# Two-block transformer kernel: last values, latent values and latent norms move into the steps of the first attention loop

### What is the reference?

```python
# differential attention, 4 heads: two softmax maps, a = p0 - lam * p1
o_a = rmsnorm(a @ v, subln_g) * (1 - lam_init)
# latent attention, 4 heads, on the latent c (256 wide)
q_lat = rmsnorm(einsum('blhd,hdc->blhc', qb, b_w_uk), b_q_norm)
s = einsum(q_lat, c) * B_SCALE + bias, only selected keys
o_b = einsum(softmax(s) @ c, b_w_uv)       # the kernel takes c @ b_w_uv first ("vlat")
h = h + concatenate([o_a, o_b]) @ w_out
```

### Which lines change?

The four spreads of the latent queries' norms, their eight scalings by VectorE, the last projection unit and the latent values leave the place ahead of the loop and are done inside its steps 0 to 7 (`beside_first`, `latent_scale`). To make banks free for them, a unit's turn and value product share one bank (columns 0 to 383 and 384 to 511), so a turn now waits for the saved output of the unit two before. The latent scores go to banks 6 and 7. The norm of the differential heads starts one step earlier, and the first half of the output product is cut into four parts of eight calls, in steps 15 to 18.

```diff
@@ -506,23 +506,23 @@
         SEG_A = seg([unit_a(i, h) for i in range(2) for h in range(AH)])
         SEG_B = seg([unit_b(i, h) for i in range(2) for h in range(BH)])
         SEG_1 = (SEG_A[0], SEG_B[1])
-        SUBLN = SEG_B[0] + 1
+        SUBLN = SEG_B[0]
         HEADS_ROOT, SUBLN_ROOT = 3, 4
         LAT_ROOT = [7, 9]
         SPREADS1 = 1 + 2 * AH + BH
         SPREAD_USED = [2] + [3 + n for n in range(2 * AH)] + [12 + 2 * h for h in range(BH)]
 
         def spread_bank(n):
-            return bank[4 + n % 3]
+            return bank[4 + n % 3] if n < 9 else bank[6][:, T2 * (n % 2):T2 * (n % 2) + T2]
 
         def score_bank(u, g, m):
-            return bank[4 + g % 2] if u["kind"] == "m" else bank[2 * (g % 2) + m]
+            return {"a": bank[2 * (g % 2) + m], "b": bank[6 + g % 2], "m": bank[4 + g % 2]}[u["kind"]]
 
         def turn_bank(u, g):
             return bank[6 + g % 2] if u["kind"] == "m" else bank[4 + g % 2]
 
         def o_cols(u):
-            return 256 if u["kind"] == "m" else 0
+            return 256 if u["kind"] == "m" else 384
 
         SEG_M = [seg([unit_m(i, h) for i in range(2) for h in range(MH)]) for l in range(LAYERS)]
 
@@ -919,7 +919,7 @@
                 u = units_all[g]
                 act.wait_ge(S("o_ready"), g + 1)
                 b, M, nq = u["base"], u["M"], u["nq"]
-                src = bank[6 + g % 2][b:b + M, o_cols(u):o_cols(u) + nq]
+                src = turn_bank(u, g)[b:b + M, o_cols(u):o_cols(u) + nq]
                 if u["kind"] == "a":
                     link(copy(u["out"], src, ACT.Copy))
                     copy(sq[:, u["h"], P * u["i"]:P * u["i"] + nq], src, ACT.Square).then_inc(S("o_saved"), 1)
@@ -1023,13 +1023,13 @@
             save(23, lambda: value_copy(va[:, 1, 256:512], bank[3][:, 0:256], 1))
 
             def save_last(g):
-                if g == 0:
+                if g == 2:
                     save(24, lambda: copy(va[0:16, 2, :], bank[7][0:16, :], ACT.Copy, scale=lamb[0:16, 0:1]))
-                if g == 1:
-                    for t, b in ((0, 6), (2, 5), (1, 7)):
-                        nq = TOKENS1[t][1]
-                        act.wait_ge(S("vlat_ready"), 2 if t == 2 else 1 if t == 0 else 3)
-                        copy(vlat[0:nq, t, :], bank[b][0:nq, :], ACT.Copy).then_inc(S("vlat_saved"), 1)
+                if g in (3, 5, 7):
+                    t = (g - 3) // 2
+                    nq = TOKENS1[t][1]
+                    act.wait_ge(S("vlat_ready"), t + 1)
+                    copy(vlat[0:nq, t, :], bank[6 if t == 0 else 7][0:nq, :], ACT.Copy).then_inc(S("vlat_saved"), 1)
 
             def subln_root(g):
                 if g == SUBLN:
@@ -1311,7 +1311,7 @@
                 u = units_all[g]
                 pe.wait_ge(S("probs_ready"), g + 1)
                 if g >= 2:
-                    pe.wait_ge(S("o_saved" if u["kind"] == "m" else "aT_saved"), g - 1)
+                    pe.wait_ge(S("o_saved"), g - 1)
                 nq = u["nq"]
                 for k, nk in key_tiles(u):
                     ins = nc.tensor.transpose(turn_bank(u, g)[0:nk, nq * k:nq * k + nq],
@@ -1327,7 +1327,7 @@
                 kts = key_tiles(u)
                 for v in u["v"]:
                     for k, nk in kts:
-                        ins = mm(bank[6 + g % 2][b:b + M, o_cols(u):o_cols(u) + nq], v(k, nk), u["aT"][0:nk, g % 2, nq * k:nq * k + nq],
+                        ins = mm(turn_bank(u, g)[b:b + M, o_cols(u):o_cols(u) + nq], v(k, nk), u["aT"][0:nk, g % 2, nq * k:nq * k + nq],
                                  start=(k == 0), stop=(k == len(kts) - 1))
                 ins.then_inc(S("o_ready"), 1)
 
@@ -1369,7 +1369,7 @@
                           skip_group_check=True)
 
             def spread_row(n, mat, rows, T):
-                if n >= 3:
+                if 3 <= n < 9:
                     pe.wait_ge(S("spread_used"), SPREAD_USED[n - 3])
                 mm(spread_bank(n)[:, 0:T], row_mat[rows:rows + 32, P * mat:P * mat + P], rstd[rows:rows + 32, 0, 0:T],
                    start=True, stop=True).then_inc(S("spread_ready"), 1)
@@ -1509,39 +1509,60 @@
             pe.wait_ge(S("spread_used"), SPREAD_USED[4])
             first_saved(pe, 23)
             scores(1)
-            for h in range(BH):
-                spread_latent(h)
-            q0, nq = TOKENS1[2]
-            both_halves = lambda j, k: ring_r[:, j:j + 2, 256 * k:256 * k + 256]
-            j_lo = slot_of[A_IN1 + 10]
-            for k in range(KT):
-                ins = split_mm(bank[7][0:nq, :], hg_hi[:, k, q0:q0 + nq], hg_lo[:, k, q0:q0 + nq],
-                               both_halves(4, k), both_halves(j_lo, k), k == 0, k == KT - 1)
-            ins.then_inc(S("proj_ready"), 1)
-            pe.wait_ge(S("spread_used"), SPREAD_USED[11])
-            pe.wait_ge(S("wu_loaded"), 32)
-            for t, b in ((0, 6), (2, 5), (1, 7)):
+            def last_unit(k0, k1):
+
+                q0, nq = TOKENS1[2]
+                both_halves = lambda j, k: ring_r[:, j:j + 2, 256 * k:256 * k + 256]
+                j_lo = slot_of[A_IN1 + 10]
+                for k in range(k0, k1):
+                    ins = split_mm(bank[7][0:nq, :], hg_hi[:, k, q0:q0 + nq], hg_lo[:, k, q0:q0 + nq],
+                                   both_halves(4, k), both_halves(j_lo, k), k == 0, k == KT - 1)
+                if k1 == KT:
+                    ins.then_inc(S("proj_ready"), 1)
+
+            def latent_values(t, b):
                 q0, nq = TOKENS1[t]
-                if t == 1:
-                    first_saved(pe, U1 - 1)
                 for c in range(2):
                     ins = mm(bank[b][0:nq, :], uT[:, 12 + c, q0:q0 + nq], w_uv[:, c, :], start=(c == 0), stop=(c == 1))
                 ins.then_inc(S("vlat_ready"), 1)
-            pe.wait_ge(S("spread_used"), SPREAD_USED[12])
+
+            def beside_first(g):
+                if g == 0:
+                    last_unit(0, 4)
+                if g == 1:
+                    last_unit(4, KT)
+                if g == 2:
+                    pe.wait_ge(S("spread_used"), SPREAD_USED[8])
+                    latent_values(0, 6)
+                if g == 4:
+                    first_saved(pe, 24)
+                    latent_values(1, 7)
+                    pe.wait_ge(S("vlat_saved"), 1)
+                    spread_latent(0)
+                    spread_latent(1)
+                if g == 6:
+                    pe.wait_ge(S("vlat_saved"), 2)
+                    latent_values(2, 7)
+                    pe.wait_ge(S("spread_used"), SPREAD_USED[10])
+                    spread_latent(2)
+                    spread_latent(3)
 
             def scores_1(g):
                 if g in (2, 3):
                     pe.wait_ge(S("spread_used"), SPREAD_USED[2 + 2 * g])
+                if g == SEG_B[0]:
+                    pe.wait_ge(S("spread_used"), SPREAD_USED[12])
+                    pe.wait_ge(S("vlat_saved"), 3)
                 if g >= 2:
                     scores(g)
 
             def turn_1(g):
-                if g == 1:
-                    pe.wait_ge(S("vlat_saved"), 3)
+                if g == 0:
+                    pe.wait_ge(S("spread_used"), SPREAD_USED[8])
                 turn(g)
 
             def pv_1(g):
-                if g == 0:
+                if g == AH:
                     first_saved(pe, U1 - 1)
                 pv(g)
 
@@ -1559,12 +1580,31 @@
                            ).then_inc(S("subln_psum"), 1)
 
             def first_heads(g):
-                if g == SEG_1[1] - 1:
-                    pe.wait_ge(S("scores_taken"), SEG_1[1])
+                n0 = 8 * (g - SEG_1[1] + 1)
+                if n0 < 0:
+                    return
+                if n0 == 0:
+                    pe.wait_ge(S("scores_taken"), SEG_A[1])
                     pe.wait_ge(S("subln_done"), AH)
-                    down(A_OUT1, 0, 2, lambda k: mixT[:, k, 0:T2], lambda k: [])
-
-            steps(SEG_1, (scores_1, 0), (first_heads, 1), (turn_1, 2), (pv_1, 3), (subln, 3))
+                for n in range(n0, n0 + 8):
+                    c, f, d = n // 16, n // 8 % 2, n % 8
+                    if n % 16 == 0:
+                        loaded(pe, A_OUT1 + c)
+                    ins = mm(y_half(d), down_view(A_OUT1 + c)[:, f, P * d:P * d + P], mixT[:, 2 * c + f, 0:T2],
+                             start=n < 8 and d % 2 == 0, stop=False, skip_group_check=True)
+                    if n % 16 == 15:
+                        ins.then_inc(S("down_used"), 1)
+
+            for g in range(SEG_1[1] + 3):
+                if g < SEG_1[1]:
+                    scores_1(g)
+                beside_first(g)
+                if 2 <= g < SEG_1[1] + 2:
+                    turn_1(g - 2)
+                if g >= 3:
+                    pv_1(g - 3)
+                    subln(g - 3)
+                first_heads(g)
             down(A_OUT1, 2, 4, lambda k: obT[:, k - AH, 0:T2], lambda k: [("o_saved", SEG_B[0] + k + 1)])
             ffn(1, A_FFN2, 2)
```

(10 more changed lines are left out.)

### What does the profiler show before the change?

One profiled execution on the slowest core, in us unless ns is written; L12 is line 12 of the kernel. 1 busy time (PEld: TensorE's weight loads), 2 busy tenths in 40 slices (PEclk: granted clock), 3 DMA queues, 4 the chain that ended last, 5 costly groups with the idle time before them and its releaser, 6 DMA issues.

```text
span 1241.4 us, 18712 instructions
## 1 busy us (share of the span) xinstructions
PE 1144.2 (92%) x7870; PEld 876.2 (71%) x7870; DVE 518.6 (42%) x986; ACT 428.1 (34%) x764; POOL 40.8 (3%) x46
## 2 busy tenths in 40 slices
PE   8999999999999999999999899777699988997775
PEld 7999999987578999999887655333178665443321
DVE  5665546795534666554763310010057521110001
ACT  5433345443544443344454311110045541110001
POOL 0000000110010000000400000000021000000000
PEclk9999999999889999999999899888899998998887
DMA  9745442651304555553574599999987746999995
GB/s 368 293 170 172 172 166 102 223 176 69 136 4 185 185 184 190 181 193 137 193 292 193 191 423 421 422 422 422 423 323 299 289 177 270 421 422 422 422 422 223
DMA packets 45914, 322.73 MB, mean 260 GB/s; under 512 B 5384, under 2 KB 5640, under 8 KB 7808
## 3 DMA queue, kind: packets, MB, share of 16 engines
q1 hardware_dynamic: 44304, 314.71, 64.4%
q0 software_dynamic: 688, 3.69, 0.9%
q10 hardware_dynamic: 832, 3.05, 0.7%
HBM read 320.36 MB, written 3.16 MB: 261 GB/s over the span
## 4 chain that ended last, share of the span: by engine, by line
PE 74%; DMA 18%; DVE 5%; ACT 2%; issue 1%; SPq 1%; ACTq 0%; DVEq 0%
PE bank L1242 13%; PE bank L1244 13%; PE bank L1243 13%; DMA arena<-in_stream 9%; PE bank L1792 5%; PE bank L1252 5%; DMA G<-in_stream 4%; PE bank L1771 4%; PE bank L1811 3%; PE bank L1306 2%; PE bank L1668 2%; DMA sm<-in_stream 2%; PE bank L1330 2%; PE bank L1296 2%; DMA ring<-in_stream 2%; PE bank L1827 1%
## 5 line engine op out<-in xcount | busy, mean ns | idle before, releaser
L1242 PE MATMUL bank<-r_hi,w_hi 128*128 128x272 f32 (+1 forms) x928 | 266.1, 287 | 0.0
L1244 PE MATMUL bank<-r_hi,w_lo 128*128 128x272 f32 (+1 forms) x928 | 265.6, 286 | 0.0
L1243 PE MATMUL bank<-r_lo,w_hi 128*128 128x272 f32 (+1 forms) x928 | 265.1, 286 | 0.0
L1925 DVE TENSOR_TENSOR w_lo<-ring,w_hi 128x2048 fp32r<-128x2048 f32 x65 | 148.9, 2293 | 130.6 <-ACT w_hi L848 130.6
L848 ACT ACTIVATE w_hi<-ring 128x2048 fp32r<-128x2048 f32 x65 | 124.5, 1917 | 207.5 <-PE bank L1244 207.5
L1242 PEld LDWEIGHTS bank<-r_hi,w_hi 128*128 128x128 f32 x928 | 176.2, 190 | 0.2
L1244 PEld LDWEIGHTS bank<-r_hi,w_lo 128*128 128x128 f32 x928 | 176.1, 190 | 0.0
L1243 PEld LDWEIGHTS bank<-r_lo,w_hi 128*128 128x128 f32 x928 | 175.7, 189 | 0.1
L2409 DVE TENSOR_TENSOR arena<-arena,bank 128x256 f32<-128x256 f32 x16 | 6.7, 422 | 237.1 <-ACT arena L1138 237.1
L1138 ACT ACTIVATE arena<-bank 128x256 f32<-128x256 f32 x16 | 6.1, 384 | 255.1 <-PE bank L1792 255.1
L1792 PE MATMUL bank<-arena 128*32 128x512 f32 x384 | 58.4, 693 | 23.2 <-DMA arena<-in_stream 23.1
(11 more groups left out here) (367 smaller groups left out, 1994.8 us busy)
## 6 DMA issues: line engine op xcount, KB each, us to landing
ring<-in_stream SPq DMA_DIRECT2D x153, 1024.0 KB, 5.2
arena<-in_stream SPq DMA_DIRECT2D x74, 1024.0 KB, 26.2
sm<-in_stream SPq DMA_DIRECT2D x18, 1024.0 KB, 26.1
G<-in_stream SPq DMA_DIRECT2D x10, 1024.0 KB, 25.8
w_ukv<-in_stream SPq DMA_DIRECT2D x10, 1024.0 KB, 25.9
xn<-in_stream SPq DMA_DIRECT2D x10, 1024.0 KB, 26.2
sq<-in_stream SPq DMA_DIRECT2D x10, 1024.0 KB, 26.5
mixT<-in_stream SPq DMA_DIRECT2D x8, 1024.0 KB, 26.3
```

The costliest lines, as they stand in the source:

```text
L1242: mm(dst, w_high, x_high, start=first, stop=False)
L1243: mm(dst, w_high, x_low, start=False, stop=False)
L1244: return mm(dst, w_low, x_high, start=False, stop=last)
L1925: V.tensor_tensor(w_lo[:, q % 2, :], chunk((A_FFN1, A_FFN2)[f] + q), w_hi[:, q % 2, :].bitcast(F32), ALU.subtract).then_inc(S("w_lo_ready" ...
```

### How fast was the old version?

| what | value |
|---|---|
| median of three runs | 1235.06 us (1232.74 to 1235.78) |
| profiled execution, its own time | 1243.24 us |
| its span, first to last instruction | 1241.4 us |
| mean granted TensorE clock | 0.951 |
| TensorE busy (PE) | 1144.2 us, 92% |
| VectorE busy (DVE) | 518.6 us, 42% |
| ScalarE busy (ACT) | 428.1 us, 34% |
| chain of waits, by engine | PE 74%, DMA 18%, DVE 5%, ACT 2% |

### What was expected?

Around the first attention TensorE was taken to set the end, by its own work or by waiting for VectorE's short steps. Savings of 3 + 1.5 + 0.7 x 3 = 6.6 us gave 1228.5 us, 8 times in 10 between 1221 and 1236 us.

### Faster or slower?

About level: a run takes 0.48% more time than it did.

The changed kernel takes 1241.26 us (median of 19 runs, 1239.19 to 1246.98), the kernel before 1235.78 us in the same comparison (19 runs, 1232.74 to 1240.84). The ratio is 1.0048, 95% interval 1.0034 to 1.0062: the change makes the kernel slower, by 5.5 us between the medians. The profiled execution of the changed kernel took 1243.32 us, its span is 1241.5 us and its mean granted clock 0.957.

What follows compares the result with a forecast made beforehand.

Steps and rivals of the forecast that it cites:

- The forecast of 3 us from the spreads and scalings: Before the loop, TensorE has little work for 3.4 us behind VectorE's scalings; moving spreads and scalings into steps saves 3 us.
- TensorE's wait of 1.50 us ahead of the turn of unit 1: At the loop's start, the first turn's wait for weights is filled by moved matrix work: 1.5 us saved.
- The 5.45 us: Matrix work of the last projection unit and latent values, ahead of the first turn, said to fill its 1.5 us wait.
- the sum: All savings around the first attention together: 3 + 1.5 + 0.7 x 3 = 6.6 us, giving 1228.5 us.
- The chance of 0.7 that the low stretch at 325 us is avoided: Half clock for about 10 us shortly after the loop's start; avoided with chance 0.7, counted as 0.7 x 3 us.
- The 3 us given for ending that stretch: Full clock in the loop's early 10 us saves 5 us of TensorE work, but VectorE then limits: 3 us counted.
- The second low stretch, at 355 us: Half clock behind the 1.23 us wait for the norm's reciprocal; expected to stay, nothing counted.
- the output product in parts: Cutting the output product into eights moves work but removes none: nothing counted.
- The way to a slower kernel that was named: Shared bank: gaps of about 0.3 us in 16 steps, longer half clock; 5 + 5 us against 4.5 saved, 1240 us.

Runs made afterwards that it cites:

- second profile: The kernel before, unchanged, profiled again; the profiled execution took 1236.44 us.
- third profile: The kernel before, unchanged, profiled once more; the profiled execution took 1237.69 us.
- the one with the tail undone: The changed kernel with the norm a step later and the output product's first half in one piece, as before the change: 1240.83 us, ratio 1.0053 to the kernel before.
- the kernel before with its wait filled: The kernel before with three matrix products nobody reads put into TensorE's wait of 1.50 us ahead of unit 1's turn: 1237.79 us, ratio 1.0018.

### Why was the prediction wrong: new waits for old ones, and the half clock moved to where it costs more?

The main cause: in the changed kernel TensorE waits 2.20 us at unit 8, the first latent unit, for work that the change itself moved into the loop, and behind this wait its clock falls to half for 14 us (335.5 to 349.2 us) in steps that only TensorE bounds. Filling just this wait with five products that nobody reads brings the time from 1241.26 to 1235.80 us, the level of the kernel before (1235.78 us). Nothing was removed and unit 8 starts no earlier, so what comes back is the clock: from the scores of unit 8 to the end of the next wait, the one behind the norm's reciprocal, the profiles show 19.70 us with the wait left and 14.26 with it filled, 5.4 us less. Taking this wait and one of 1.05 us away, by putting the scalings and copies first in their steps on VectorE and ScalarE, gives 1231.47 us.

What stays open is how this adds up against the kernel before. With its wait filled the changed kernel takes 70.0 us from unit 0 to the second half of the output product in its one profile, the kernel before 73.5 to 77.1 us in three, and still their medians are equal. One profile of the filled kernel does not tell why.

Point by point:

- The forecast of 3 us from the spreads and scalings taken from ahead of the loop was mis-sized; about 0.6 us is there. From the scores of unit 0 to those of unit 2 it took 16.40 us before (304.30 to 320.70) and 8.35 us after (304.67 to 313.02), 8.05 us less. But 5.34 us of latent values and 2.11 us of spreads were only put off: in the changed kernel's timeline their parts last 1.71, 1.81 and 1.82 us, and 1.06 and 1.05 us. The 3.4 us read from the chain of waits as a stall were mostly TensorE's own work. Its timeline in the kernel before shows the scores of unit 1 and more spreads in this time, and a wait of only 0.21 us:

```profile
306.51 0.76 PE L1306 MATMUL bank<-arena 128*128 128x144 f32 x4
307.19 1.67 PE L1374 MATMUL bank<-rstd,mixT 32*128 32x256 f32 x6
309.08 0.69 PE L1374 MATMUL bank<-rstd,mixT 32*128 32x256 f32 x2 [0.21 <-DVE arena L2193]
```

The chain named VectorE because it was the later of two engines that were both at work.
- TensorE's wait of 1.50 us ahead of the turn of unit 1 was forecast to be filled by moved work, and it is: that wait is gone. The 5.45 us that the forecast gave for the last projection unit and the latent values together are the latent values alone; the projection unit stood ahead of them and took another 5.6 us (309.70 to 315.25). The 1.5 us do not hang on this.
- The step that failed: the sum, 4.5 us for removed waits and 0.7 x 3 us for the clock, counted the removed waits and no new ones. Moved work brought its consumers' waits along, 1.05 us at the third part of the latent values and 2.20 us at unit 8, 3.25 us together. From unit 0 to unit 8, at full clock, the kernel before takes 30.0 us (its second profile) and the changed one 30.1. The whole move came to nothing there. With both waits gone, by the other order on VectorE and ScalarE, it is 26.7 us, and these 3.3 us were the gain to be had there.
- The chance of 0.7 that the low stretch at 325 us is avoided, counted as 2.1 us, came true only in the letter. The stretch went from its old place, but the clock fell 10 us later, in the latent units, which leave VectorE more room: at full clock it is busy for 9.33 of 15 us there (changed kernel, wait filled), against 8.66 of 10 us from 325 to 335 us (second profile of the kernel before). From unit 8 to the second half of the output product the changed kernel takes 49.1 us, against 39.9 us with the wait filled and 40.7 to 43.7 us in three profiles of the kernel before. Of the 9.2 us to the filled kernel, 3.8 belong to the later part, where the changed kernel has a second low stretch and the filled one none.
- The 3 us given for ending that stretch fit the execution that was profiled (33.4 us from unit 0 to unit 8, against 30.0 us in the second profile, which has no such stretch), but that execution took 1243.24 us where the timed ones had a median of 1235.06 us. This 8 us gap stood in the table and was not used. Two more profiles have 10.2 and 17.1 us at half clock around the attention where the first has 20.5, and one of them has none at 325 us, so part of what was to be saved was not in every execution. The gap is not all in the attention: of the 6.8 us between the first and the second profile, 3.6 lie from unit 0 to the second half of the output product and 3.1 behind it.
- The second low stretch, at 355 us, was forecast to stay, and in the changed kernel's profile it did (0.60 from 355 to 360 us). That the output product in parts brings nothing held too: with norm and output product put back as before, the kernel takes 1240.83 us.
- The way to a slower kernel that was named, turns that wait about 0.3 us each for ScalarE's saved output because two products share a bank, did not happen: the profile has no wait of TensorE for a saved output in the loop. Its price was near (1240 us forecast, 1240.6 by its own sum, 1241.26 measured), in part by luck: longer half clock was in it too, but the other half of its 10 us were gaps that are not there.

The Trainium skill, page "TensorE: Matmul & The Clock Gate", Part 1, says that the clock gate has two states, 1.2 and 2.4 GHz, and follows how busy TensorE has lately been. By that rule a filled wait keeps the clock up, and these traces agree: 1.00 from 335 to 350 us with the wait filled, 0.54 with the wait left. The fall at 306.4 us in the third profile of the kernel before has no wait ahead of it that the rows show; what set it off is open.

### What carries over to other kernels?

Before work is moved into a loop, list who needs its results next, and put it at the head of its engine's step if that engine idles there; here the order alone made 9.8 us. When TensorE waits a microsecond or two, price the wait with the clock that may follow it, by how much the next steps lean on TensorE alone. If the profiled execution is far from the timed median, what it shows of the clock need not hold for the timed executions; take a second profile before a saving is built on it.

### What did the runs show of the hardware?

- A wait of 2.20 us, after one of 1.05 us some 8 us earlier, was followed 0.7 us later by half clock, in both profiles that have this wait left open, for 14 and 17 us. TensorE's rows have it busy for 14.96 of 15 us there, by modelled ends. Why the stretch was longer than the 10 us in the first profile of the kernel before is not settled.
- The same wait in the same program may or may not be followed by half clock. The wait of 1.50 us before unit 1's turn was followed by it in two of three profiles of the kernel before (at 325 and 327 us). The one behind the norm's reciprocal (1.16 to 1.23 us) was followed by it in five of the eight profiles, and not in the two with a filled wait nor in the one with the tail undone.
- Half clock also came without such a wait: in the third profile of the kernel before from 306.4 to 313.3 us, with TensorE shown as busy for 20.00 of the 20 us from 300 to 320 us, and in the kernel before with its wait filled for 3.4 us from 310.1 us on, with 0.21 us of idle time ahead.
- Half clock cost less than half its length: the stretch of 10.2 us at 325 us cost 3.4 us (33.4 against 30.0 us), the one of 13.7 us behind unit 8 5.4 us (19.70 against 14.26 us), and the 23.9 us of both low stretches in the changed kernel 9.2 us (49.1 against 39.9 us). At full clock VectorE is busy for 8.66 of 10 us at the first place and 9.33 of 15 us at the second, which fits the smaller share at the first; this reason is argued, not tested.
